# An encoder trunk: 64-row products in pairs, one gate moved, one norm in quarters

## The chip, the cores and the metric

The kernel runs on the 8 cores of one Trainium2 chip. Every core runs the same program on its own rows; the cores exchange nothing. The metric is device time in microseconds of the slowest core. A core has a matrix engine (TensorE, PE in the profile; PEld is its weight load), VectorE (DVE), ScalarE (ACT), GpSimd (POOL) and SyncE (SP, which issues the DMAs here). Matrix products write to PSUM, of 8 banks of 128 partitions with 512 f32 values each. All other on-chip data is in SBUF, also of 128 partitions.

## The reference

One sequence of 1024 tokens with 1024 features goes through two layers. Layer 0 mixes tokens with a gated unit (gMLP), layer 1 with attention over a window of two chunks of 64 tokens. Keys and values are computed once, after layer 0. Each layer also has a SwiGLU feed-forward part (FFN) with 2816 hidden columns. Every part is `h = h + post_norm(f(pre_norm(h)))`, with RMS norms. Cut to what matters:

```python
def gmlp_mixer(hn, w_in, b_in, ln_g, ln_b, w_s, b_s, w_out):
    z = jax.nn.gelu(hn @ w_in + b_in)
    u, v = jnp.split(z, 2, axis=-1)
    v = layer_norm(v, ln_g, ln_b)
    v = v.reshape(bsz, nb, 128, 8, 256)                  # blocks of 128 tokens, 8 groups
    ws = jnp.where(gmlp_block_mask()[None], w_s, 0)      # chunk 0 doesn't see chunk 1
    mixed = jnp.einsum('gij,bnjgd->bnigd', ws, v) + b_s.T[None, None, :, :, None]
    return (u * mixed.reshape(bsz, seq, 2048)) @ w_out

def shared_kv(h, kv_norm, w_kv, cos, sin):
    kv = rms_norm(h, kv_norm) @ w_kv                     # 1024 -> 256
    k, v = jnp.split(kv, 2, axis=-1)
    k = apply_rope(k.reshape(bsz, seq, 2, 64), cos, sin)
    ...                                                  # each chunk sees itself and the one before

def swiglu(hn, w_gate_up, w_down):
    gate, up = jnp.split(hn @ w_gate_up, 2, axis=-1)
    return (jax.nn.silu(gate) * up) @ w_down

for layer in range(2):
    if layer == 1: k_band, v_band = shared_kv(h, ...)
    h = h + rms_norm(mix(rms_norm(h, ...)), norm_mix_post[layer])
    h = h + rms_norm(swiglu(rms_norm(h, ...)), norm_ffn_post[layer])
```

## The kernel before

**Rows.** A core owns 128 tokens ("own"): its rows 64 to 127 are the second chunk of a mixing block, its rows 0 to 63 the first chunk of the next block. It also computes 64 more tokens ("halo"), the first chunk of the former block, through layer 0, since mixing and attention need the chunk before. Layer 1 runs on the own rows alone.

**Products.** f32 accuracy is made from three products of rounded parts: high rows by high weights, low rows by high weights, high rows by low weights. Weights come in 100 units of 1 MB (`raw`). ScalarE rounds a unit to its high part (`hi`, `WH`, L1035), VectorE subtracts for the low part (`lo`, `WL`, L1333; `half_lo` L1338 does half a unit). Four buffers of each exist. Rows are transposed on PE, then scaled and rounded by ScalarE (`xt_hi`, L1087), and VectorE makes their low part (`xt_lo`, L1350), into `XS` or, for the queries, `XQ`. PE's products on own rows are at L586, those on halo rows at L593. SyncE issues units in order, each once its `raw` buffer has been read; the unit U_O + 2 also waits for the rotated keys (`k_rot`).

**Order.** Each engine's list is written out by hand, and semaphores tie them together. Nothing reorders it.

**Mixing** (`mix`, L745) is called four times, once for two of the eight groups. Two products on 128 rows (L752) write bank MIX. Then two products on 64 rows and 64 output rows (L755), for the own rows' first chunk, write partitions 0 to 63 of bank MIX + 1, side by side. `gate` (L1465) adds the bias and multiplies by u with six VectorE operations (L1472), and `hidden_transposes` (L740 own, L742 halo) turns the result for the next product.

**FFN of layer 0.** Eleven blocks c of 256 hidden columns. ScalarE's list for a block is: round a unit, `silu` on own rows (with the halo rows' shift, L1102), `hidden_hi` of block c - 1 (copy of the transposed block, L1092), round the next unit, `halo_silu` (L1247). VectorE's list: split a unit, sum of the halo parts (L1556), own gate (L1558), `hidden_lo` of block c - 1, split the next unit, halo gate (L1566). PE transposes block c - 1 behind the products of block c, but block 0 in the middle of block 2 (c = 2), as the code below shows.

**Keys.** `keys` (L884) multiplies transposed rows `XK` by the raw f32 weights. For the halo, eight products over k, of 64 output rows and 256 columns, add up in partitions 0 to 63 of one bank. Six run before the first four transposes of own rows, two between these and the other four (`norm_transposes`, L718). `halo_keys` on VectorE (L1614) scales the rope table, then multiplies, copies the values and adds, straight from PSUM. Behind it on VectorE stand the low parts of `XQ`, a weight split and the own keys.

**Third norm** (n = 3, after attention). `residual` (L1394) makes the new `h_own` in two halves of 512 columns. PE transposes each half, four products each (L718), into banks TR and TR + 1. ScalarE makes the four high parts of a half, VectorE half a weight split and then the four low parts. While the norm is computed PE runs eleven products of no use (`keep_busy`, L882).

## Time and profile before

| what | value |
|---|---|
| median of 3 runs | 449.14 us (448.46 to 449.36) |
| profiled execution | 448.77 us, of which the span of the slowest core is 447.0 |
| spans of the 8 cores | 445.3 to 447.0 us |
| PE busy | 436.5 us, 98% |
| DVE, ACT busy | 339.7 us (76%), 281.2 us (63%) |
| one 128x512 product record, mean | 0.39 us |
| DMA | mean 247 GB/s |

An engine's share says how full it is, not what its work is worth. PE is busy at 98% and its records overlap: each is listed with the time until its own end, while the next has already started. What a product costs is thus the distance between starts. A timeline row merges equal neighbours: it gives the start of the first, the time to the end of the last, and their number. In brackets stands how long the engine had been idle before, and who released it. A row with PEld is the weight load ahead of a product.

### The profile page before, as it was taken

What the parts mean: (1) busy time and instruction counts of PE and PEld (TensorE: products, weight loads), DVE (VectorE), ACT (ScalarE), POOL (GpSimd) and SP (SyncE); (2) the same over time, 40 slices, a digit from 0 to 9 for tenths busy, and PEclk for the clock granted to TensorE, in tenths of its full rate; (3) what the DMA queues carried; (4) which work ended last, traced back from release to release, by engine and by line L of the source; (5) the groups of instructions that cost most, each with busy time, mean ns of one, the idle gap of its engine ahead of it and who ended that gap; (6) DMA issues with size and microseconds to landing.
All of it is one profiled execution on the core that took longest, in us unless ns stands there. A gap on an engine that the chain in (4) does not pass through costs nothing.

```text
span 447.0 us, 5380 instructions; the slowest of 8 cores (445.3 to 447.0 us)
## 1 busy us (share of the span) xinstructions
PE 436.5 (98%) x2054; PEld 350.6 (78%) x2054; DVE 339.7 (76%) x368; ACT 281.2 (63%) x339; POOL 31.2 (7%) x53
## 2 busy tenths in 40 slices
PE   8899999999999999999999999999999999999994
PEld 7688887777887787888888888877767788888883
DVE  2859689998646969666767645379887999999882
ACT  3788655554346787566565553385866987778751
POOL 3202020000010600000000000040000100000000
PEclk9999999999999999999999999999999999999998
DMA  8999979865642499866655656620899899999941
GB/s 198 340 345 335 327 267 266 298 224 191 207 180 94 158 290 301 287 235 229 241 188 196 239 226 244 225 95 0 248 309 350 308 309 329 348 338 345 345 160 47
DMA packets 16957, 110.19 MB, mean 247 GB/s; under 512 B 2506, under 2 KB 2506, under 8 KB 4388
## 3 DMA queue, kind: packets, MB, share of 16 engines
q1 hardware_dynamic: 16740, 109.78, 72.2%
q8 instruction: 16, 0.26, 0.2%
q10 hardware_dynamic: 192, 0.07, 0.1%
q14 instruction: 9, 0.07, 0.1%
HBM read 109.32 MB, written 0.52 MB: 246 GB/s over the span
## 4 chain that ended last, share of the span: by engine, by line
PE 85%; DVE 6%; DMA 4%; ACT 3%; issue 1%; POOL 0%; SPq 0%; DVEq 0%; POOLq 0%; ACTq 0%
PE ps L586 55%; PE ps L593 22%; DMA raw<-weights 4%; DVE WL L1333 2%; PE ps L740 2%; DVE XS L1350 1%; PE ps L742 1%; PE ps L718 1%; PE ps L755 1%; ACT WH L1035 1%; PE ps L887 1%; PE ps L752 1%; ACT prob L1287 1%; ACT XS L1087 1%; PE ps L955 0%
## 5 line engine op out<-in xcount | busy, mean ns | idle before, releaser
L1333 DVE TENSOR_TENSOR WL<-raw,WH 128x2048 fp32r<-128x2048 f32 x94 | 214.1, 2288 | 50.5 <-ACT WH L1035 49.7
L1035 ACT ACTIVATE WH<-raw 128x2048 fp32r<-128x2048 f32 x96 | 183.4, 1915 | 58.9 <-PE ps L586 53.0
L586 PE MATMUL ps<-WH,XS 128*128 128x512 f32 x480 | 121.1, 393 | 0.6 <-ACT WH L1128 0.5
L586 PEld LDWEIGHTS ps<-WH,XS 128*128 128x128 f32 x480 | 89.1, 188 | 19.9 <-ACT WH L1128 0.7
L586 PE MATMUL ps<-WL,XS 128*128 128x512 f32 x240 | 65.3, 391 | 1.1 <-DVE WL L1414 1.1
L586 PE MATMUL ps<-WH,HS 128*128 128x512 f32 x240 | 59.5, 390 | 0.0
L586 PEld LDWEIGHTS ps<-WL,XS 128*128 128x128 f32 x240 | 45.0, 188 | 11.6 <-DVE WL L1414 2.2
L586 PEld LDWEIGHTS ps<-WH,HS 128*128 128x128 f32 x240 | 44.9, 188 | 9.3
L593 PE MATMUL ps<-WH,XS 128*128 128x512 f32 x152 | 42.7, 400 | 0.1
L593 PE MATMUL ps<-WL,XS 128*128 128x512 f32 x152 | 41.4, 392 | 0.1
L593 PEld LDWEIGHTS ps<-WL,XS 128*128 128x128 f32 x152 | 28.3, 188 | 7.1 <-DVE WL L1333 1.4
L1102 ACT ACTIVATE shift<-ps 64x512 f32<-64x512 f32 x19 | 11.3, 595 | 34.7 <-PE ps L586 34.5
L593 PEld LDWEIGHTS ps<-WH,XS 128*128 128x128 f32 x152 | 27.5, 188 | 6.5 <-issue 0.8
L586 PE MATMUL ps<-WL,HS 128*128 128x512 f32 x120 | 32.3, 391 | 0.0
L586 PEld LDWEIGHTS ps<-WL,HS 128*128 128x128 f32 x120 | 22.4, 188 | 4.7
L593 PE MATMUL ps<-WH,HS 128*128 128x512 f32 x76 | 20.9, 396 | 0.0
L593 PE MATMUL ps<-WL,HS 128*128 128x512 f32 x76 | 20.3, 389 | 0.0
L593 PEld LDWEIGHTS ps<-WL,HS 128*128 128x128 f32 x76 | 14.3, 188 | 3.0
L593 PEld LDWEIGHTS ps<-WH,HS 128*128 128x128 f32 x76 | 13.9, 188 | 3.4 <-issue 0.8
L1092 ACT ACTIVATE HS<-ps 128x384 fp32r<-128x384 f32 (+2 forms) x26 | 12.7, 488 | 5.3 <-PE ps L742 5.3
L1226 ACT ACTIVATE u_own<-ps,h_rstd_o 128x256 f32<-128x256 f32 x22 | 10.4, 475 | 7.0 <-PE ps L586 6.7
L523 POOL TENSOR_SCALAR y_ms_h<-y_ssq_h 64x1 f32<-64x1 f32 x2 | 0.4, 185 | 202.8 <-ACT xn_halo L1056 202.8
(173 smaller groups left out, 423.3 us busy)
## 6 DMA issues: line engine op xcount, KB each, us to landing
raw<-weights SPq DMA_DIRECT2D x98, 1024.0 KB, 10.0
ln<-ln_gb SPq DMA_DIRECT2D x4, 512.0 KB, 15.6
g_post<-gains SPq DMA_DIRECT2D x4, 512.0 KB, 8.6
raw<-weights SPq DMA_DIRECT2D x2, 512.0 KB, 9.4
h_own<-x_own SPq DMA_DIRECT2D x1, 512.0 KB, 5.1
y<-xn_own SPq DMA_DIRECT2D x2, 256.0 KB, 2.1
h_halo<-x_halo SPq DMA_DIRECT2D x1, 256.0 KB, 6.9
ws<-ws_first SPq DMA_DIRECT2D x1, 256.0 KB, 20.8
```

The source lines that it names most:

```text
L586: mm = nc.tensor.matmul(dst, own_part(x, k, part), w[split(u) % NW][:, slot * width:(slot + 1) * width], start=k == first, stop=k == last)
L593: mm = nc.tensor.matmul(dst, x[:, k, P:2 * P], w[split(u) % NW][:, slot * width:(slot + 1) * width], start=k == first, stop=k == last)
L718: mm = nc.tensor.transpose(view[:, i, :], src[0:r, k * P:(k + 1) * P], ident[0:r, 0:r])
L740: mm = nc.tensor.transpose(dst[:, 0:P], u_own[r][:, i * P:(i + 1) * P], ident[:, :])
L742: mm = nc.tensor.transpose(dst[:, P:2 * P], u_pad[r][:, i * P:(i + 1) * P], ident[:, :])
L752: nc.tensor.matmul(ps[:, MIX, c], ws[:, g, :], v_own[:, g * GROUP:(g + 1) * GROUP], start=True, stop=True)
L755: mm = nc.tensor.matmul(ps[0:CHUNK, MIX + 1, c], ws[0:CHUNK, g, 0:CHUNK], v_next[s % 2][:, c], start=True, stop=True)
L1035: nc.scalar.activation(WH[split(i) % NW][:, :], raw[r][:, :], ACT.Copy).then_inc(w_hi, 1)
L1092: nc.scalar.activation(hid_hs(e, slice(0, tok)), view[..., 0:tok], ACT.Copy).then_inc(hs_hi, 1)
L1102: nc.scalar.activation(shift[e % 2][:, :], ps[HALO:P, 2 + j % 2, :], ACT.Copy).then_inc(shifted, 1)
L1226: nc.scalar.activation(u_own[c % 2][:, 0:256], ps[:, j % 2, 0:256], ACT.Silu, scale=h_rstd["o"][:, 0:1]).then_inc(act_own, 1)
L1333: nc.vector.tensor_tensor(WL[split(i) % NW][:, :], raw[RAW[i][0]][:, :], f(WH[split(i) % NW][:, :]), ALU.subtract).then_inc(w_lo, 1)
```

## The change

Five edits, in the diff below.

- `mix`: of the two 64-row products, the second now writes partitions 64 to 127 of bank MIX + 1 (`chunk(e)`). The gate reads it there.
- Halo keys: of the eight products, those with even k add up in partitions 0 to 63 and those with odd k in partitions 64 to 127. VectorE copies the upper half to SBUF (`kv_halo`), waits, adds the lower half, waits, and then does what it did, from SBUF.
- FFN of layer 0, block 1 alone: ScalarE's halo silu stands ahead of `hidden_hi` of block 0 and of a rounding, VectorE's halo gate ahead of `hidden_lo` of block 0 and of a split.
- Third norm: the first half of `h_own` is made in two quarters, with a semaphore each. PE's first two transposes wait for the first quarter, the other two for the second; ScalarE's high parts are released two by two.
- The first half's four transposes there go to banks 2 and 3, two to a bank, instead of one bank.

```diff
+    kv_halo = sb("kv_halo", [HALO, 2 * P], at=at_uh + 3 * KB)
...
-        return [(ps[:, TR + q, :].rearrange("p (k t) -> p k t", k=KT // 2), slice(q * KT // 2, (q + 1) * KT // 2))
-                for q in (own_halves(n) if n else range(2))]
+        banks = [(ps[:, TR + q, :].rearrange("p (k t) -> p k t", k=KT // 2), slice(q * KT // 2, (q + 1) * KT // 2))
+                 for q in (own_halves(n) if n else range(2))]
+        if n == 3:
+
+            banks[0] = (ps[:, 2:4, :].rearrange("p b (k t) -> p (b k) t", t=2 * P)[:, :, 0:P], banks[0][1])
+        return banks
...
+                    elif n == 3 and q == 0:
+                        pe.wait_ge(quarter_new, 1)
                     else:
                         pe.wait_ge(h_new, Y_BEFORE[n, t] + q + 1)
                     for i, k in enumerate(range(ks.start, ks.stop)):
+                        if n == 3 and q == 0 and i == 2:
+                            mm.then_inc(quarter_tr, 1)
+                            pe.wait_ge(h_new, Y_BEFORE[n, t] + 1)
                         mm = nc.tensor.transpose(view[:, i, :], src[0:r, k * P:(k + 1) * P], ident[0:r, 0:r])
                     mm.then_inc(x_tr, 1)
...
-                    mm = nc.tensor.matmul(ps[0:CHUNK, MIX + 1, c], ws[0:CHUNK, g, 0:CHUNK], v_next[s % 2][:, c], start=True, stop=True)
+                    mm = nc.tensor.matmul(ps[chunk(e), MIX + 1, c], ws[0:CHUNK, g, 0:CHUNK], v_next[s % 2][:, c], start=True, stop=True)
...
-            halo_keys = ps[0:CHUNK, 2 + S_KV % 2, 0:2 * P]
+            def keys_of_halo(ks):
+                r = RAW[U_KV][0]
+                for k in ks:
+                    mm = nc.tensor.matmul(ps[chunk(k % 2), 2 + S_KV % 2, 0:2 * P], XK[:, k, P:TOK], raw[r][:, k * 2 * P:(k + 1) * 2 * P],
+                                          start=k < 2, stop=k >= KT - 2)
+                return mm
...
-            keys(range(6), slice(P, TOK), halo_keys, 0, KT - 1)
+            keys_of_halo(range(6))
             norm_transposes(2, "o", [0])
-            keys(range(6, KT), slice(P, TOK), halo_keys, 0, KT - 1).then_inc(keys_halo, 1)
+            keys_of_halo(range(6, KT)).then_inc(keys_halo, 1)
             norm_transposes(2, "o", [1])
             pe.wait_ge(xk_ready, 1)
...
+                elif n == 3 and q == 0:
+                    act.wait_ge(quarter_tr, 1)
                 else:
                     act.wait_ge(x_tr, XT_BEFORE[n, t] + q + 1)
...
+                    if n == 3 and q == 0 and i == 2:
+                        act.wait_ge(x_tr, XT_BEFORE[n, t] + 1)
                     nc.scalar.activation(dst[:, i, :], view[:, i, :], ACT.Copy, scale=gain_t[:, GAIN[n, t], k:k + 1]).then_inc(x_hi, 1)
...
                     silu(layer, c)
+                    if layer == 0 and c == 1:
+                        halo_silu(c)
                     if c >= 1:
                         hidden_hi(H_F[layer] + c - 1)
                     hi(base + 2 * c + 1 + NW)
-                    if layer == 0:
+                    if layer == 0 and c != 1:
                         halo_silu(c)
...
-                for c in ([slice(0, D)] if t == "h" else [half_of(o) for o in own_halves(n)]):
+                columns = [slice(0, D)] if t == "h" else [half_of(o) for o in own_halves(n)]
+                if n == 3:
+
+                    columns = [slice(0, BANK // 2), slice(BANK // 2, BANK), columns[1]]
+                for i, c in enumerate(columns):
                     dst = xn_own if n == 4 else h_tile[t]
                     nc.vector.scalar_tensor_tensor(out=dst[:, c], in0=tmp[t][:, c], scalar=y_rstd[t][:, 0:1], in1=h_tile[t][:, c],
-                                                   op0=ALU.mult, op1=ALU.add).then_inc(h_new, 1)
+                                                   op0=ALU.mult, op1=ALU.add).then_inc(quarter_new if n == 3 and i == 0 else h_new, 1)
...
-                    for rows_u, dst, bank in ((slice(CHUNK, P), u_own, MIX), (slice(0, CHUNK), u_halo, MIX), (slice(0, CHUNK), u_own, MIX + 1)):
-                        op = nc.vector.scalar_tensor_tensor(out=dst[s % 2][rows_u, c], in0=ps[rows_u, bank, c], scalar=bs_t[rows_u, g:g + 1],
+                    for rows_u, dst, rows_m, bank in ((chunk(1), u_own, chunk(1), MIX), (chunk(0), u_halo, chunk(0), MIX), (chunk(0), u_own, chunk(e), MIX + 1)):
+                        op = nc.vector.scalar_tensor_tensor(out=dst[s % 2][rows_u, c], in0=ps[rows_m, bank, c], scalar=bs_t[rows_u, g:g + 1],
...
+            def halo_gate(c):
+                r = c % 2
+                dve.wait_ge(act_halo, N_V + N_U + c + 1)
+                nc.vector.scalar_tensor_tensor(out=u_halo[r][:, 0:256], in0=u_halo[r][:, 256:BANK], scalar=h_rstd["h"][:, 0:1],
+                                               in1=u_halo[r][:, 0:256], op0=ALU.mult, op1=ALU.mult).then_inc(hidden, 1)
+
...
+                    if layer == 0 and c == 1:
+                        halo_gate(c)
                     if c >= 1:
                         hidden_lo(e - 1)
                     lo(base + 2 * c + 1 + NW)
-                    if layer == 0:
-                        dve.wait_ge(act_halo, acts + c + 1)
-                        nc.vector.scalar_tensor_tensor(out=u_halo[r][:, 0:256], in0=u_halo[r][:, 256:BANK], scalar=h_rstd["h"][:, 0:1],
-                                                       in1=u_halo[r][:, 0:256], op0=ALU.mult, op1=ALU.mult).then_inc(hidden, 1)
+                    if layer == 0 and c != 1:
+                        halo_gate(c)
...
-                table, rows_k = rope_h[0:CHUNK, :, :], ps[0:CHUNK, 2 + S_KV % 2, 0:2 * P]
+                table, both, rows_k = rope_h[0:CHUNK, :, :], ps[:, 2 + S_KV % 2, 0:2 * P], kv_halo[:, :]
                 scale_table("h", table, 1)
                 dve.wait_ge(keys_halo, 1)
+                nc.vector.tensor_copy(rows_k, both[chunk(1), :]).then_inc(keys_moved, 1)
+                dve.wait_ge(keys_moved, 1)
+                nc.vector.tensor_tensor(rows_k, both[chunk(0), :], rows_k, ALU.add).then_inc(keys_moved, 1)
+                dve.wait_ge(keys_moved, 2)
                 products(rows_k[:, 0:P], ka_halo[0:CHUNK, :], kb_halo[0:CHUNK, :], table, NKV, k_prod)
```

VectorE in blocks 1 and 2 of layer 0's FFN, before. `WL` rows are weight splits, `HS` rows `hidden_lo` of block 0, `u_halo_79` is block 1's halo buffer, and `u_halo_78` block 2's.

```order
L1333 TENSOR_TENSOR WL_61<-raw_52,WH_57 128x2048
L1556 TENSOR_TENSOR u_halo_79<-ps,shift_96 64x512
L1558 SCALAR_TENSOR_TENSOR u_own_77<-ps,h_rstd_o,u_own_77 128x256
L1406 TENSOR_TENSOR HS<-ps,HS 128x2x128
L1408 TENSOR_TENSOR HS<-ps,HS 128x2x64
L1333 TENSOR_TENSOR WL_62<-raw_53,WH_58 128x2048
L1566 SCALAR_TENSOR_TENSOR u_halo_79<-u_halo_79,h_rstd_h 64x256
L1333 TENSOR_TENSOR WL_59<-raw_54,WH_55 128x2048
L1556 TENSOR_TENSOR u_halo_78<-ps,shift_95 64x512
```

The same place of VectorE's list after:

```order
L1356 TENSOR_TENSOR WL_61<-raw_52,WH_57 128x2048
L1589 TENSOR_TENSOR u_halo_79<-ps,shift_97 64x512
L1591 SCALAR_TENSOR_TENSOR u_own_77<-ps,h_rstd_o,u_own_77 128x256
L1574 SCALAR_TENSOR_TENSOR u_halo_79<-u_halo_79,h_rstd_h 64x256
L1433 TENSOR_TENSOR HS<-ps,HS 128x2x128
L1435 TENSOR_TENSOR HS<-ps,HS 128x2x64
L1356 TENSOR_TENSOR WL_62<-raw_53,WH_58 128x2048
L1356 TENSOR_TENSOR WL_59<-raw_54,WH_55 128x2048
L1589 TENSOR_TENSOR u_halo_78<-ps,shift_96 64x512
```

The halo gate of block 1 (the row that reads `h_rstd_h`) moved ahead of the two `HS` rows and a split. ScalarE in the same blocks, before, where `WH` rows are roundings and the `HS` row is the copy of block 0:

```order
L1035 ACTIVATE WH_57<-raw_52 128x2048
L1102 ACTIVATE shift_96<-ps 64x512
L1226 ACTIVATE u_own_77<-ps,h_rstd_o 128x256
L1092 ACTIVATE HS<-ps 128x2x192
L1035 ACTIVATE WH_58<-raw_53 128x2048
L1247 ACTIVATE u_halo_79<-u_halo_79,h_rstd_h 64x256
L1035 ACTIVATE WH_55<-raw_54 128x2048
```

The same place of ScalarE's list after:

```order
L1052 ACTIVATE WH_57<-raw_52 128x2048
L1123 ACTIVATE shift_97<-ps 64x512
L1247 ACTIVATE u_own_77<-ps,h_rstd_o 128x256
L1270 ACTIVATE u_halo_79<-u_halo_79,h_rstd_h 64x256
L1113 ACTIVATE HS<-ps 128x2x192
L1052 ACTIVATE WH_58<-raw_53 128x2048
L1052 ACTIVATE WH_55<-raw_54 128x2048
```

Here the halo silu (`u_halo_79`) moved ahead of the copy and a rounding. VectorE at the halo keys, between the own rows' `XK` and the low parts of `XQ`, before:

```order
L1338 TENSOR_TENSOR WL_61<-raw_51,WH_57 128x1024
L1611 TENSOR_SCALAR rope_h<-rope_h,h_rstd_h 64x64
L1597 TENSOR_TENSOR ka_halo<-ps,rope_h 64x128
L1598 TENSOR_TENSOR kb_halo<-ps,rope_h 64x2x32
L1599 TENSOR_TENSOR kb_halo<-ps,rope_h 64x2x32
L1619 TENSOR_SCALAR val_89<-ps,h_rstd_h 64x128
L1605 TENSOR_TENSOR krot_halo<-ka_halo,kb_halo 64x2x32
L1606 TENSOR_TENSOR krot_halo<-ka_halo,kb_halo 64x2x32
L1350 SCALAR_TENSOR_TENSOR XQ<-ps,gain_t,XQ 128x128 x8
```

The same place of VectorE's list after:

```order
L1361 TENSOR_TENSOR WL_61<-raw_51,WH_57 128x1024
L1644 TENSOR_SCALAR rope_h<-rope_h,h_rstd_h 64x64
L1651 COPY kv_halo<-ps 64x256
L1653 TENSOR_TENSOR kv_halo<-ps,kv_halo 64x256
L1630 TENSOR_TENSOR ka_halo<-kv_halo,rope_h 64x128
L1631 TENSOR_TENSOR kb_halo<-kv_halo,rope_h 64x2x32
L1632 TENSOR_TENSOR kb_halo<-kv_halo,rope_h 64x2x32
L1656 TENSOR_SCALAR val_89<-kv_halo,h_rstd_h 64x128
L1638 TENSOR_TENSOR krot_halo<-ka_halo,kb_halo 64x2x32
L1639 TENSOR_TENSOR krot_halo<-ka_halo,kb_halo 64x2x32
L1373 SCALAR_TENSOR_TENSOR XQ<-ps,gain_t,XQ 128x128 x8
```

Two operations are new, the copy out of PSUM and the sum, and the products behind them read `kv_halo`.

## Rows read from the trace of the kernel before

**Rows 1.** Page, part 4: shares of the chain that ended last.
```profile
PE 85%; DVE 6%; DMA 4%; ACT 3%; issue 1%; POOL 0%; SPq 0%; DVEq 0%; POOLq 0%; ACTq 0%
```

**Rows 2.** Timeline of PE, 71.4 to 74 us (start, length, engine, line, idle).
```profile
71.68 1.02 PE L752 MATMUL ps<-v_own,ws 128*128 128x256 f32 x4
...
72.64 1.07 PE L755 MATMUL ps<-v_next,ws 64*64 64x256 f32 x4
```

**Rows 3.** Timeline of PE, 327.2 to 329.4 us.
```profile
327.26 1.08 PE L955 MATMUL ps<-pT,val 128*64 128x256 f32 x8
...
328.28 1.10 PE L938 MATMUL ps<-kT,qT 64*64 64x128 f32 x32
```

**Rows 4.** Timeline, 296.5 to 308 us: halo keys and transposes.
```profile
298.60 2.80 PE L887 MATMUL ps<-raw,XK 128*64 128x256 f32 x12
...
300.56 1.41 DVE L1400 SCALAR_TENSOR_TENSOR h_own<-t_own,y_rstd_o,h_own 128x512 f32<-128x512 f32 x2 [0.22 <-POOL y_rstd_o L531]
...
301.36 0.42 PEld L718 LDWEIGHTS ps<-ident,h_own 128*128 128x128 f32 x4 [0.41 <-DVE h_own L1400]
...
301.94 1.08 PE L887 MATMUL ps<-raw,XK 128*64 128x256 f32 x4
...
302.95 0.66 PE L718 MATMUL ps<-ident,h_own 128*128 128x128 f32 x4
```

**Rows 5.** Timelines, 140 to 192 us: FFN blocks 1 and 2, layer 0.
```profile
165.10 0.68 DVE L1556 TENSOR_TENSOR u_halo<-ps,shift 64x512 f32<-64x512 f32 x1
...
168.72 1.07 PE L586 MATMUL ps<-WL,XS 128*128 128x512 f32 x4
...
169.81 0.47 DVE L1566 SCALAR_TENSOR_TENSOR u_halo<-u_halo,h_rstd_h 64x256 f32<-64x256 f32 x1
...
170.43 0.30 PE L740 MATMUL ps<-ident,u_own 128*128 128x128 f32 x1 [0.64 <-DVE u_halo L1566]
...
176.13 0.47 DVE L1566 SCALAR_TENSOR_TENSOR u_halo<-u_halo,h_rstd_h 64x256 f32<-64x256 f32 x1
...
180.00 0.27 PE L740 MATMUL ps<-ident,u_own 128*128 128x128 f32 x1
```

**Rows 6.** Timelines, 296.5 to 324 us: DVE's run behind the last transposes.
```profile
303.65 0.69 DVE L1370 TENSOR_TENSOR XK<-ps,gain_t 128x512 f32<-128x512 f32 x1 [0.90 <-PE ps L718]
...
305.39 0.24 DVE L1611 TENSOR_SCALAR rope_h<-rope_h,h_rstd_h 64x64 f32<-64x64 f32 x1
...
305.66 0.28 DVE L1597 TENSOR_TENSOR ka_halo<-ps,rope_h 64x128 f32<-64x128 f32 x1
...
308.86 2.62 PEld L586 LDWEIGHTS ps<-WH,XQ 128*128 128x128 f32 x12 [0.38 <-DVE XQ L1350]
...
321.90 0.41 DVE L1598 TENSOR_TENSOR qb<-ps,rope_o 128x256 f32<-128x256 f32 x1
```

**Rows 7.** Timeline, 306 to 324 us: the load that own keys release.
```profile
312.18 0.81 SPq L444 DMA_DIRECT2D raw<-weights  x2
...
319.17 1.92 ACT L1035 ACTIVATE WH<-raw 128x2048 fp32r<-128x2048 f32 x1 [1.34 <-DMA raw<-weights]
```

**Rows 8.** Timeline, 337 to 360 us: third norm.
```profile
345.85 1.41 DVE L1400 SCALAR_TENSOR_TENSOR h_own<-t_own,y_rstd_o,h_own 128x512 f32<-128x512 f32 x2 [0.24 <-POOL y_rstd_o L531]
...
347.19 1.22 DVE L1338 TENSOR_TENSOR WL<-raw,WH 128x1024 fp32r<-128x1024 f32 x1
...
348.53 1.12 DVE L1350 SCALAR_TENSOR_TENSOR XS<-ps,gain_t,XS 128x128 fp32r<-128x128 f32 x4
...
351.88 0.77 PEld L586 LDWEIGHTS ps<-WH,XS 128*128 128x128 f32 x4 [0.50 <-DVE XS L1350]
```

**Rows 9.** Timelines, 78.9 to 84.3 us: a gate and its transposes.
```profile
79.09 0.47 DVE L1472 SCALAR_TENSOR_TENSOR u_own<-ps,bs_t,u_own 64x256 f32<-64x256 f32 x1
...
83.37 0.27 PE L740 MATMUL ps<-ident,u_own 128*128 128x128 f32 x1
```

**Rows 10.** Windows at the end (us, busy per engine, clock, DMA).
```profile
442.00:447.00 5.00, 0.00 (x0) 0.00 (x0) 2.25 (x4) 0.03 (x1) 0.82 (x2) 0.64 0.28 105
```

5 lines of the change are left out of this document (3 added, 2 removed).

## The prediction

> **What bounds the kernel now.** Read first the chain that ended last: 85% of it is PE, 6% DVE, 4% DMA and 3% ACT [rows 1]. TensorE works through one list of matrix products, so an edit is worth what it takes out of that list, or out of a stretch where PE stands and waits. The timelines then show, for each place the change touches, whether PE or another engine ends last there. Four places count, and I take them in the order of time.
>
> **Mixing, 72 to 110 us: pairs.** Before each mixing step PE runs two full 128-row products (L752) and then two 64-row products (L755). Each f32 product is two records. Records overlap in these rows, so their slot is read from rows of different length: twelve keys records of the same 256 columns take 2.80 us and four take 1.08, so one record more costs (2.80 - 1.08) / 8 = 0.215 us [rows 4]. Four full records of mixing take 1.02 us and the four 64-row ones just as long, 1.07 us [rows 2]. So they run one behind another, although each uses a quarter of the array. Now the second product writes partitions 64 to 127. The nearest rows for this are L955, 64-column products whose outputs alternate between the two partition halves as the new ones do: eight records take 1.08 us, the time in which four keys records of the same size run where all write the lower half [rows 3, 4]. L938, with 64x64 tiles like the new products, packs even better: 32 records of 128 columns in 1.10 us [rows 3]. So four records need two slots instead of four, and a mixing step gets 2 x 0.215 = 0.43 us shorter. There are four steps: **-1.72 us**. The bounds are 0 (no overlap) and -1.72 (two cannot overlap further).
>
> The Trainium skill speaks against this: "TensorE: Matmul & The Clock Gate", the section on packing small matmuls, says that a weight load overlaps running matmuls only if it goes to other row groups. The two new products share their rows, so by that rule this term would be near nothing and the total that of the first rival. L955 shares its rows too and overlaps all the same [rows 3], so this trace does not follow the rule.
>
> Does the saving stay? DVE is nearly full here, so I look at the narrowest wait: gate 0 ends at 79.56 and its transposes start at 83.37 [rows 9], 3.8 us of room. By the last step PE is 1.72 us earlier at most, so 2.1 us are left even if DVE does not move at all. The gate's six operations keep their sizes.
>
> **Layer 0's FFN, block 1: the gate.** PE's group at 168.72 has four records in 1.07 us; with 0.39 us for the last (the mean of such a record in the table of the page) the slot is about 0.227, so its place ends at 169.63. The transposes come at 170.43, when DVE's halo gate (169.81 to 170.28) is done [rows 5]: 0.80 us of PE lost. (The row calls 0.64 idle because it lets the last product run on to its end.) Now ScalarE's halo silu and DVE's halo gate stand before the hidden copy and the weight split. The halo sum ends at 165.78 [rows 5]; add a silu and a gate of about 0.5 us each and the gate ends near 166.8, 2.8 us before PE wants it. **-0.80 us.** What goes late instead: ScalarE's copy of hidden block 0 (from 165.3 to about 166.2), then its weight rounding and DVE's split, about 0.95 us each, and block 2's halo gate by some 0.6 us. That gate ended at 176.60 against transposes at 180.00 [rows 5]; 3.4 us of room less 0.6 and 0.8 leaves 2.0. The split that is late is for the second unit of block 3, which PE does not reach for 4 us. Bounds: -0.80 and 0.
>
> **Halo keys, 298.6 to 309 us.** The eight keys products for the halo now alternate between halves. The first six fill time in which PE would wait anyway: the transposes behind them, at 301.36, were released by DVE's new h_own [rows 4]. 12 records become 6 slots and nothing starts earlier. The last two stand between the two groups of transposes, 301.94 to 302.95; h_own's second half is there by 301.97 (300.56 + 1.41), so two slots less bring the second transposes 0.43 us forward. These release DVE (0.90 us idle on PE, then 303.65), which from there on runs without a hole to the last XQ split, for which PE waits until 308.86 [rows 6]. So PE is not the bound in this stretch; DVE is, and DVE gets more work: the copy of 64x256 out of PSUM, and the sum of the halves, each with a wait on the one before. No row has just these. A 128x256 operation reading PSUM takes 0.41 us; a dependent operation starts 0.03 us after its forerunner ends (305.39 + 0.24, then 305.66) [rows 6]. Value taken: 2 x 0.44 = +0.88. From below, the 64x128 operation at 0.28 gives 0.62 [rows 6]; from above, a 64x256 operation at 0.47 gives 1.00 [rows 9]. A gain is excluded, as both are added. Net: +0.88 - 0.43 = **+0.45 us** (+0.19 to +0.57; +0.88 if keys do not pair).
>
> Is it paid to the end? Yes, by my reading: the same DVE run goes on to the own keys, whose end lets SP issue the next weights at 312.18; ScalarE waits for their landing until 319.17 and only then turns to the exponentials [rows 7]. So both PE's list and the load move by the same 0.45 us.
>
> **Third norm, 345.9 to 351.9 us: quarters.** ScalarE gets its first transposed quarter about 0.5 us sooner. But PE's last wait here is for XS's second low part, at 351.88, and DVE makes it: residual, half a split (347.19 to 348.41), XS low part (348.53), the other half, the last XS part [rows 8]. ScalarE's earlier values can remove only the small hole before 348.53. The residual gets a third operation: 256 against 128 columns cost 0.41 against 0.28 [rows 6], so 0.13 per 128 columns and some 0.14 fixed per operation. DVE follows its own work with some 0.08 us of overlap, so the XS part would start at 347.19 + 0.14 + 1.22 - 0.08 = 348.47 instead of 348.53: **-0.06 us** (-0.2 to +0.15).
>
> **Sum.** -1.72 - 0.80 + 0.45 - 0.06 = -2.13 us. The profiled execution took 448.77 us (span 447.0 and 1.8 around it), so it would take 446.6. It lies 0.37 below the median of 449.14; from the median the forecast is 447.0 us. With the bounds of each term it runs from 446.5 to 448.2, where the gate or a mixing step yields only part.
>
> **Rivals.**
> *Pairs do not overlap.* Same row group, 64x64 tiles that each want their weights at once. For it: the old 64x64 products had no overlap at all [rows 2], though all went to one half. Against: L955 and L938 [rows 3]. Then -0.80 + 0.88 - 0.06 = +0.02: 449.2 us, no change. This is the outcome which that rule of the Trainium skill would give.
> *The gate's wait only changes its name.* ScalarE's chain behind the earlier silu is later by 0.95 us; were a split or hidden copy needed at once, most of the 0.80 would return. For it: ScalarE was idle only because it waited for those transposes. Against: the room computed above. 447.8 us.
> *Slower: TensorE's clock falls around the halo keys.* PE's pause before the first transposes grows from 0.41 us by 6 x 0.215 = 1.29 to 1.7 us, and two more short ones follow by 309. The granted clock at the end of the kernel averages 0.64 over 5 us without a matmul [rows 10]; at levels 1.0 and 0.5 that is 3.6 us low, so it stayed high for 1.4 us at least. If PE's some 6.3 us of work up to 308.86 ran at 1.2 instead of 2.4 GHz, that would add up to 6.3 less 1.5 of waits, 4.8 us: 451.8 us. It decides from 2.1 us of such work on. Against: the pause is hardly longer than what the clock outlasted there.
>
> **How the numbers follow.** Forecast 0.78; no pairs 0.09; gate returned 0.08; clock 0.04; something unseen 0.01. The range 446.0 to 448.8 takes in the forecast's bounds with 0.4 us of spread below, and the second rival, and leaves out the first and third. About 0.2% (0.9 us) is what a measurement of this kernel can tell from none. Nearly all of the forecast and the second rival is below 448.2: faster 0.85. The first rival and a little of the forecast: same 0.10. The rest, slower 0.05.
>
> **What would show it.** Right: L755's row in mixing lasts about 0.64 us instead of 1.07, four times; no wait on the halo gate near 170; the two added DVE operations within 0.9 us, the wait for XQ at PE about 0.9 us instead of 0.38; the last wait in the third norm still on XS's low part. Wrong: four records of a mixing pair starting one by one; a granted clock below 1.0 between 298 and 310 us; a new PE wait on a weight split in blocks 2 to 4; PE's exponentials wait no later than before although own keys are.

## The result: 447.1 us, against 447.0 forecast

| | before | after |
|---|---|---|
| time, median of six runs (lowest) | 448.87 us (448.46) | 447.14 us (446.82) |
| ratio after to before, 95% interval | | 0.9955 (0.9944 to 0.9966) |
| profiled execution, and its slowest core's span | 448.77, 447.0 us | 446.82, 445.0 us |
| PE, DVE, ACT busy | 436.5, 339.7, 281.2 us | 432.8, 341.1, 281.1 us |

The change makes the kernel 0.45% faster, about 2 us. In some executions one die, or both, runs at a lower granted clock and takes some per cent longer, as one of the six of after did (484.24 us); the ratios leave these out. PE is busy 3.7 us less, for a span shorter by 2.0; 1.4 us of DVE work came in. PE still makes 86% of the chain that ended last, 85% before [rows 1].

**Mixing.** The timelines of PE and its weight loads in after (start, length, engine, line, operation, count; in brackets idle time before and who ended it):

```profile
71.84 1.02 PE L763 MATMUL ps<-v_own,ws 128*128 128x256 f32 x4
72.79 0.65 PE L766 MATMUL ps<-v_next,ws 64*64 64x256 f32 x4
...
73.37 1.20 PE L599 MATMUL ps<-WH,XS 128*128 128x512 f32 x4
...
72.79 0.19 PEld L766 LDWEIGHTS ps<-v_next,ws 64*64 64x64 f32 x4 [0.33 <-issue]
```

The four records of the 64-row products last 0.65 us instead of 1.07 [rows 2], and the next product starts 0.58 us behind their start. Record by record, they start in pairs: two at 72.79, 0.007 us apart, and two at 73.06; in before each starts at least 0.21 us behind the one ahead. All four weight loads lie within 0.19 us (0.62 in before), so the loads for the two column halves overlap although they use the same 64 rows. All four mixing steps show the same 0.65.

**Block 1 of layer 0's FFN.** PE and DVE in after:

```profile
164.76 0.48 DVE L1574 SCALAR_TENSOR_TENSOR u_halo<-u_halo,h_rstd_h 64x256 f32<-64x256 f32 x1 [0.18 <-ACT u_halo L1270]
...
166.94 4.49 DVE L1356 TENSOR_TENSOR WL<-raw,WH 128x2048 fp32r<-128x2048 f32 x2 [1.17 <-ACT WH L1052]
...
167.17 1.08 PE L592 MATMUL ps<-WL,XS 128*128 128x512 f32 x4
168.08 0.27 PE L751 MATMUL ps<-ident,u_own 128*128 128x128 f32 x1
...
175.07 0.47 DVE L1574 SCALAR_TENSOR_TENSOR u_halo<-u_halo,h_rstd_h 64x256 f32<-64x256 f32 x1
...
177.65 0.27 PE L751 MATMUL ps<-ident,u_own 128*128 128x128 f32 x1
```

The halo gate (L1574) now ends at 165.24, and the transposes at 168.08 have no bracket: PE did not wait, where it stood until 170.43 before [rows 5]. The gate of block 2 ends at 175.54 and its transposes start at 177.65, 2.1 us of room. The line at 166.94 is where the late work shows: DVE waits 1.17 us for ScalarE's rounding, but no PE wait follows from it: the gain is kept, as gate_alone shows below.

**Halo keys.** PE, DVE, SyncE's queue (SPq) and ScalarE in after, and two windows over the pauses (us, busy time of PE, PEld, DVE, ACT and POOL, granted clock, DMA share, GB/s):

```profile
298.97 0.66 PE L729 MATMUL ps<-ident,h_own 128*128 128x128 f32 x4 [1.24 <-DVE h_own L1427]
299.56 0.65 PE L904 MATMUL ps<-raw,XK 128*64 128x256 f32 x4
300.14 0.66 PE L729 MATMUL ps<-ident,h_own 128*128 128x128 f32 x4
...
302.57 0.24 DVE L1644 TENSOR_SCALAR rope_h<-rope_h,h_rstd_h 64x64 f32<-64x64 f32 x1
302.85 0.43 DVE L1651 COPY kv_halo<-ps 64x256 f32<-64x256 f32 x1
303.31 0.42 DVE L1653 TENSOR_TENSOR kv_halo<-ps,kv_halo 64x256 f32<-64x256 f32 x1
303.76 0.28 DVE L1630 TENSOR_TENSOR ka_halo<-kv_halo,rope_h 64x128 f32<-64x128 f32 x1
...
306.91 2.59 PEld L592 LDWEIGHTS ps<-WH,XQ 128*128 128x128 f32 x12 [1.25 <-DVE XQ L1373]
...
310.23 0.81 SPq L450 DMA_DIRECT2D raw<-weights  x2
...
317.21 1.92 ACT L1052 ACTIVATE WH<-raw 128x2048 fp32r<-128x2048 f32 x1 [1.36 <-DMA raw<-weights]
...
297.00:303.00 6.00, 4.76 (x31) 3.41 (x28) 5.19 (x9) 5.60 (x15) 1.81 (x5) 1.00 0.01 3
303.00:309.00 6.00, 5.18 (x23) 4.02 (x22) 5.93 (x18) 1.52 (x3) 0.00 (x0) 1.00 0.00 0
```

The four key records between the transposes take 0.65 us instead of 1.08 [rows 4]. From the start of the copy (L1651) to the first of the old operations (L1630) are 0.91 us: that is the added DVE work. XQ's last low part is late by it, and the weight load at 306.91 waits 1.25 us instead of 0.38 [rows 6]. The two lines of windows give the granted clock in the column before the DMA share: 1.00 in both, although PE idled 1.24 us in one pause and 0.82 in the next (ahead of the first XQ product that waits).

**Third norm.** DVE and the weight loads in after:

```profile
343.88 1.54 DVE L1427 SCALAR_TENSOR_TENSOR h_own<-t_own,y_rstd_o,h_own 128x256 f32<-128x256 f32 x3 [0.24 <-POOL y_rstd_o L537]
345.34 1.22 DVE L1361 TENSOR_TENSOR WL<-raw,WH 128x1024 fp32r<-128x1024 f32 x1
346.48 1.12 DVE L1373 SCALAR_TENSOR_TENSOR XS<-ps,gain_t,XS 128x128 fp32r<-128x128 f32 x4
...
348.65 1.12 DVE L1373 SCALAR_TENSOR_TENSOR XS<-ps,gain_t,XS 128x128 fp32r<-128x128 f32 x4
...
349.82 0.76 PEld L592 LDWEIGHTS ps<-WH,XS 128*128 128x128 f32 x4 [0.43 <-DVE XS L1373]
```

The residual is three operations in 1.54 us instead of two in 1.41, and DVE has no hole before L1373. From the residual's start to the weight load that waits for XS there are 5.94 us, and 6.03 before (345.85 to 351.88) [rows 8].

### The profile page after: what moved, and what is told of

Read it like the earlier page. It is cut to its first block, busy times and chain, and to the rows that moved or that the text cites. A ratio compares the mean times of both kernels' runs of the same rounds, so it can differ in the third digit from the quotient of the medians.

```text
span 445.0 us, 5383 instructions; the slowest of 8 cores (442.4 to 445.0 us)
## 1 busy us (share of the span) xinstructions
PE 432.8 (97%) x2054; PEld 348.6 (78%) x2054; DVE 341.1 (77%) x371; ACT 281.1 (63%) x339; POOL 33.4 (7%) x53
## 4 chain that ended last, share of the span: by engine, by line
PE 86%; DVE 5%; DMA 4%; ACT 3%; issue 1%; POOL 0%; SPq 0%; DVEq 0%; POOLq 0%; ACTq 0%
PE ps L592 56%; PE ps L599 23%; DMA raw<-weights 4%; DVE WL L1356 2%; PE ps L751 1%; PE ps L753 1%; PE ps L729 1%; PE ps L763 1%; ACT prob L1310 1%; ACT xn_own L1082 1%; DVE h_own L1427 1%; PE ps L766 1%; DVE XS L1373 1%; PE ps L972 0%; ACT XS L1108 0%
```

## Experiments

Eleven kernels were run, each in five rounds beside the kernel before. One median cannot tell 0.1 us, so I also read the traces of all eight cores. The table gives the start of six products, each taken from the start of the first 64-row product in mixing (which precedes every saving), as the mean over the cores, less the same number of before. These differences follow one another along PE's list, so the first column at which a number changes names the place of the cost. In the first four columns the cores of a kernel agree within about 0.1 us. In the last two they spread, by 0.6 us in before and by 1.3 to 1.4 us in no_key_pairs and two_dve_ops, each time because one load lands late on some cores (see "Behind the keys"). A difference of 0.1 or 0.2 us there is not the change's.

| us against before | block 1's transposes | second transposes of the keys | first XQ product that waits | scores | layer 1, first product | last product | ratio of times (95%) |
|---|---|---|---|---|---|---|---|
| after | -2.54 | -3.00 | -2.14 | -2.12 | -2.09 | -2.22 | 0.9955 (0.9944 to 0.9966) |
| mix_alone | -1.74 | -1.74 | -1.75 | -1.75 | -1.72 | -1.72 | 0.9968 (0.9955 to 0.9980) |
| gate_alone | -0.79 | -0.83 | -0.84 | -0.83 | -0.91 | -0.91 | 0.9981 (0.9972 to 0.9990) |
| keys_alone | -0.01 | -0.44 | +0.42 | +0.43 | +0.37 | +0.37 | 1.0007 (0.9998 to 1.0016) |
| quarters_alone | -0.01 | -0.01 | -0.02 | -0.02 | -0.05 | -0.17 | 1.0000 (0.9991 to 1.0009) |
| two_dve_ops | -0.02 | -0.02 | +0.88 | +0.88 | +0.94 | +0.88 | 1.0025 (1.0015 to 1.0035) |
| no_key_pairs | -2.55 | -2.59 | -2.59 | -2.59 | -2.53 | -2.65 | 0.9938 (0.9924 to 0.9951) |
| key_columns | -2.53 | -2.99 | -2.75 | -2.74 | -2.72 | -2.78 | 0.9949 (0.9935 to 0.9963) |
| exps_first | -2.53 | -2.99 | -2.75 | -2.73 | -2.88 | -3.02 | 0.9948 (0.9932 to 0.9964) |
| low_first | -2.55 | -3.01 | -2.77 | -2.76 | -2.78 | -1.39 | 0.9973 (0.9960 to 0.9986) |
| low_first_late | -2.54 | -3.00 | -2.76 | -2.74 | -2.63 | -2.06 | 0.9962 (0.9948 to 0.9976) |
| both | -2.53 | -2.98 | -2.74 | -2.73 | -2.87 | -2.25 | none: only two of its runs are comparable (446.21 and 447.00 us) |

### The four parts, one at a time

**mix_alone**: the pair in mixing, and where the gate reads it.

```diff
-                    mm = nc.tensor.matmul(ps[0:CHUNK, MIX + 1, c], ws[0:CHUNK, g, 0:CHUNK], v_next[s % 2][:, c], start=True, stop=True)
+                    mm = nc.tensor.matmul(ps[chunk(e), MIX + 1, c], ws[0:CHUNK, g, 0:CHUNK], v_next[s % 2][:, c], start=True, stop=True)
```

> The kernel before with the mixing pairs alone. Theory (each of the four steps loses two slots of 0.215 us and nothing gives it back): PE's products behind the four steps start 0.43, 0.86, 1.29 and 1.72 us earlier than before, and the kernel is 1.72 us faster, ratio 0.9962. Rival (DVE, nearly full in this stretch, takes part of it back): PE's starts move less from step to step, and a wait on a gate or a split shows on PE between 75 and 125 us; the gain is then under 1.3 us.

Measured: behind the four steps PE is 0.43, 0.88, 1.31 and 1.74 us earlier, -1.74 us from block 1 on and -1.72 at the last product; nothing is given back. The prediction's first rival, pairs that do not overlap, falls, and so does the one named here.

**gate_alone**: the halo silu and the halo gate of block 1 ahead of the hidden copies and splits. Here VectorE's part; ScalarE's list is changed as in the whole change.

```diff
+                    if layer == 0 and c == 1:
+                        halo_gate(c)
                     if c >= 1:
                         hidden_lo(e - 1)
                     lo(base + 2 * c + 1 + NW)
-                    if layer == 0:
-                        dve.wait_ge(act_halo, acts + c + 1)
-                        nc.vector.scalar_tensor_tensor(out=u_halo[r][:, 0:256], in0=u_halo[r][:, 256:BANK], scalar=h_rstd["h"][:, 0:1],
-                                                       in1=u_halo[r][:, 0:256], op0=ALU.mult, op1=ALU.mult).then_inc(hidden, 1)
+                    if layer == 0 and c != 1:
+                        halo_gate(c)
```

> The kernel before with the moved halo silu and halo gate of block 1 alone. Theory: PE's second transposes of layer 0's FFN start 0.8 us earlier and everything behind keeps this; 0.8 us faster, ratio 0.9982. Rival (the chain behind the earlier silu gives it back): a wait on a split or on a hidden copy in blocks 2 to 4, and under 0.4 us gained.

Measured: -0.79 at block 1's transposes, -0.83 at the keys, -0.91 at the end. The wait did not take another name.

**keys_alone**: the halo keys as pairs, with the copy and the sum of the halves.

```diff
+                    mm = nc.tensor.matmul(ps[chunk(k % 2), 2 + S_KV % 2, 0:2 * P], XK[:, k, P:TOK], raw[r][:, k * 2 * P:(k + 1) * 2 * P],
+                                          start=k < 2, stop=k >= KT - 2)
...
+                nc.vector.tensor_copy(rows_k, both[chunk(1), :]).then_inc(keys_moved, 1)
+                dve.wait_ge(keys_moved, 1)
+                nc.vector.tensor_tensor(rows_k, both[chunk(0), :], rows_k, ALU.add).then_inc(keys_moved, 1)
+                dve.wait_ge(keys_moved, 2)
```

> The kernel before with the halo keys in pairs, their copy and their sum alone. Theory (DVE, not PE, is the bound from the last transposes to XQ): the second transposes start 0.43 us earlier, but PE's wait for XQ ends 0.45 us later than before and the kernel is 0.45 us slower, ratio 1.0010. Rival (the shorter PE list counts, the two operations are hidden): 0.4 us faster.

Measured: PE is 0.44 us earlier at the second transposes and 0.42 later at XQ, a swing of 0.86 us for the two DVE operations. They cost more than the pairs bring by the traces; the times (1.0007, 0.9998 to 1.0016) do not tell it from nothing.

**quarters_alone**: the third norm's residual in quarters, with the waits and the two banks that go with it (not shown).

```diff
+                if n == 3:
+
+                    columns = [slice(0, BANK // 2), slice(BANK // 2, BANK), columns[1]]
```

> The kernel before with the third norm's quarters alone. Theory (DVE's own work, not ScalarE, ends last there): ScalarE's high parts start 0.5 us earlier, PE's last wait in the norm ends 0.06 us earlier, time unchanged within 0.2 us. Rival (the norm's chain runs through ScalarE): 0.4 to 0.5 us faster.

Measured: -0.05 at the first product of layer 1, -0.17 at the last, too little for the times to tell. The four alone add up to -2.17 us at the scores, and together they bring -2.12. At the last product the sum is -2.43 against -2.22. Nearly all of these 0.2 us is the late load: with each core's lateness (its time from qT's copy to the first exponential, less 3.30 us) taken off, the two are -2.28 and -2.25.

### The halo keys, taken apart

**two_dve_ops**: before, with the copy and a sum as in keys_alone, but the keys stay in one half, and what the two operations write is not used. It prices the DVE work alone.

```diff
+                nc.vector.tensor_copy(kv_halo[:, :], rows_k).then_inc(keys_moved, 1)
+                dve.wait_ge(keys_moved, 1)
+                nc.vector.tensor_tensor(kv_halo[:, :], rows_k, kv_halo[:, :], ALU.add).then_inc(keys_moved, 1)
+                dve.wait_ge(keys_moved, 2)
```

> The kernel before with two VectorE operations more in the halo keys, a copy of 64x256 out of PSUM and a sum of 64x256 with a wait behind each, whose result is not used; PE's list is as before. Theory (this stretch is VectorE's, and its length is paid to the end): the second transposes as before, PE's wait for XQ ends 0.88 us later, the load that waits for the rotated keys is issued 0.88 us later, and the kernel is 0.88 us slower, ratio 1.0020. Rival (part of it is absorbed between there and the third norm): later by 0.88 at XQ, by less than 0.5 at the third norm and at the end.

Timelines of DVE and of the weight loads in two_dve_ops:

```profile
305.90 0.42 DVE L1619 COPY kv_halo<-ps 64x256 f32<-64x256 f32 x1
306.35 0.42 DVE L1621 TENSOR_TENSOR kv_halo<-ps,kv_halo 64x256 f32<-64x256 f32 x1
306.80 0.28 DVE L1598 TENSOR_TENSOR ka_halo<-ps,rope_h 64x128 f32<-64x128 f32 x1
...
309.99 2.15 PEld L587 LDWEIGHTS ps<-WH,XQ 128*128 128x128 f32 x10 [1.27 <-DVE XQ L1351]
```

From L1619 to L1598 are 0.90 us, and PE's wait for XQ grows by 0.89, from 0.38 to 1.27. All of it is paid at the end: +0.88. DVE is the bound in this stretch, one for one, and the rival falls.

**no_key_pairs**: after, with the halo keys as before.

```diff
-            keys_of_halo(range(6))
+            keys(range(6), slice(P, TOK), halo_keys, 0, KT - 1)
...
-                nc.vector.tensor_copy(rows_k, both[chunk(1), :]).then_inc(keys_moved, 1)
-                dve.wait_ge(keys_moved, 1)
-                nc.vector.tensor_tensor(rows_k, both[chunk(0), :], rows_k, ALU.add).then_inc(keys_moved, 1)
-                dve.wait_ge(keys_moved, 2)
```

> The changed kernel with the halo keys as before (no pairs, no copy, no sum). Theory (the key pairs are the one part that costs): PE's wait for XQ ends 0.45 us earlier than in the changed kernel, 2.6 us earlier than before; 446.3 us, ratio 0.9942. Rival (the parts overlap, keys don't matter beside the others): as the changed kernel, ratio 0.9955.

Measured: 0.45 us ahead of after at XQ and 0.43 at the last product. The weight load waits 0.38 us for XQ again, as in before:

```profile
308.20 2.59 PEld L591 LDWEIGHTS ps<-WH,XQ 128*128 128x128 f32 x12 [0.38 <-DVE XQ L1366]
```

**key_columns**: after, but the halves of the array take the two halves of the key columns (keys and values) instead of even and odd k. PE has pairs all the same, and there is nothing left to add.

```diff
-                    mm = nc.tensor.matmul(ps[chunk(k % 2), 2 + S_KV % 2, 0:2 * P], XK[:, k, P:TOK], raw[r][:, k * 2 * P:(k + 1) * 2 * P],
-                                          start=k < 2, stop=k >= KT - 2)
+                    for e in range(2):
+                        mm = nc.tensor.matmul(ps[chunk(e), 2 + S_KV % 2, e * P:(e + 1) * P], XK[:, k, P:TOK],
+                                              raw[r][:, (2 * k + e) * P:(2 * k + e + 1) * P], start=k == 0, stop=k == KT - 1)
...
+                nc.vector.tensor_scalar(val[1][chunk(0), :], ps[chunk(1), 2 + S_KV % 2, P:2 * P], h_rstd["h"][:, 0:1], None, ALU.mult).then_inc(proj_free, 1)
```

> The changed kernel with another pairing of the halo keys: for each k one product of the 128 key columns into partitions 0 to 63 and one of the 128 value columns into partitions 64 to 127, so there is nothing to copy or to add. Theory: 32 records of 128 columns in pairs take as long as 16 of 256 in pairs, the second transposes start 0.43 us earlier than in the kernel before's own time (after the other parts), and VectorE does no more than before: 0.86 us faster than the changed kernel, 446.0 us, ratio 0.9935. Rival (twice as many records and weight loads cost PE the pairing's gain): the two k between the transposes take as long as in the kernel before, and the time is that of the kernel without key pairs.

The transposes came early as expected (-2.99), so the rival falls, but XQ is only 0.61 us ahead of after and 0.16 ahead of no_key_pairs. DVE and the weight loads in key_columns:

```profile
303.99 0.28 DVE L1630 TENSOR_TENSOR ka_halo<-ps,rope_h 64x128 f32<-64x128 f32 x1
...
304.57 0.35 DVE L1652 TENSOR_SCALAR val<-ps,h_rstd_h 64x128 f32<-64x128 f32 x1
...
305.22 2.16 DVE L1373 SCALAR_TENSOR_TENSOR XQ<-ps,gain_t,XQ 128x128 fp32r<-128x128 f32 x8
...
307.43 1.69 PEld L591 LDWEIGHTS ps<-WH,XQ 128*128 128x128 f32 x8 [0.61 <-DVE XQ L1373]
```

XQ's low parts start at 305.22, 1.23 us behind the first key operation (L1630). In before this stretch took 1.00 (305.66 to 306.66): the value operation (L1652), which reads the upper half, starts a tenth later and the low parts behind it another tenth. DVE's whole run, from the start of XK's last gain to the end of XQ's last low part, is 5.16 us in before, 6.02 in after and 5.40 in key_columns, the same on all eight cores. 6.02 - 5.40 = 0.62 is just what XQ gained against after; the missing 0.24 is those holes. So the bound was right and the size too large by the holes. Why they open is not shown, but the first stands in mixing's gate too. There the last of the six operations reads the upper half since the change: in before it starts 0.07 us ahead of the end of the operation before it, in after and mix_alone 0.01 us behind, and a gate takes 2.87 us instead of 2.76. PE does not wait there, so it costs nothing. Against after and no_key_pairs the time itself is within what the runs can tell.

### Behind the keys: what do the exponentials wait for?

The prediction read one core: ScalarE waited for the weights of unit U_O+2, whose load the own keys release, until 319.17, and "only then" came to the exponentials [rows 7]. **exps_first** takes key_columns and puts the exponentials of the first two blocks ahead of that rounding.

```diff
-            hi(U_O + 2)
             exps(0, 0)
             exps(0, 1)
+            hi(U_O + 2)
```

> key_columns (mixing pairs, one gate, own keys' column halves without the added DVE operations, quarters) with one move on ScalarE: the exponentials of the first two score blocks are made ahead of the weight rounding of unit U_O+2, which waits for the load that the end of the own keys released. Theory (the load that own keys release ends last on the way to the exponentials): in key_columns ScalarE waits about 1.3 us for this load; the exponentials now wait for the scores instead, and everything behind them comes about 0.6 us earlier, up to the end of the kernel, ratio to before near 0.9935 and about 0.6 us below key_columns. Rival (the load only changes who waits for it): PE needs the weights of U_O+2 at the same time as before, the rounding and its split now end later, and less than 0.2 us is gained; PE then shows a wait on that unit's weights in the output projection.

ScalarE in key_columns, then in exps_first (the slowest core of each):

```profile
315.78 0.60 ACT L1304 ACTIVATE qT<-ps 128x512 f32<-128x512 f32 x1 [0.58 <-PE ps L941]
317.22 1.91 ACT L1052 ACTIVATE WH<-raw 128x2048 fp32r<-128x2048 f32 x1 [0.84 <-DMA raw<-weights]
...
319.14 0.35 ACT L1310 ACTIVATE prob<-ps,a_neg 128x128 f32<-128x128 f32 x1
```

```profile
316.28 0.60 ACT L1304 ACTIVATE qT<-ps 128x512 f32<-128x512 f32 x1 [0.58 <-PE ps L941]
319.46 0.21 ACT L1308 ACTIVATE a_snk<-a_off 128x4 f32<-128x4 f32 x1 [2.58 <-DVE a_off L1680]
319.57 0.35 ACT L1310 ACTIVATE prob<-ps,a_neg 128x128 f32<-128x128 f32 x1
```

With the load out of the way ScalarE waits 2.58 us for a_off, which DVE makes from the row maxima, and the first exponential starts 3.29 us behind the start of qT's copy instead of 3.36. On all eight cores of exps_first this distance is 3.29 or 3.30 us. The cores of before:

| core | 0 | 1 | 2 | 3 | 4 | 5 | 6 | 7 |
|---|---|---|---|---|---|---|---|---|
| load of U_O+2, issue to landing, us | 6.97 | 4.90 | 5.24 | 6.73 | 5.50 | 6.49 | 6.72 | 5.38 |
| qT's copy to the first exponential, us | 3.85 | 3.30 | 3.30 | 3.64 | 3.29 | 3.40 | 3.61 | 3.29 |
| mixing to layer 1's first product, us | 275.23 | 274.68 | 274.68 | 275.00 | 274.64 | 274.75 | 274.98 | 274.69 |

So there are two bounds. Where the load lands within some 5.5 us, the softmax of DVE and PE ends last, at 3.3 us. Where it takes 6.5 us and more, the load ends last, and what it is late by comes out whole at layer 1: the last row less the one above is 271.35 to 271.40 us on every core. In exps_first, without the load in the way, the last row is 271.92 to 271.98 on all eight.

The expected 0.6 us is thus right for a late core and wrong for the mean. In key_columns the lateness is 0 to 0.64 us, 0.19 in the mean; what came is 0.16 at layer 1 and 0.24 at the last product. The rival had the size for the mean (less than 0.2), but not the reason: PE shows no new wait in the output projection. The metric is the slowest core, so the load does count: in before and in all ten other kernels with the load ahead of the exponentials, the slowest core of the profiled execution is one on which it is late, by 0.05 to 1.40 us. The times (0.9948 against 0.9949) cannot show it; their intervals are 0.7 us to either side, and the cores differ by 1.2 us already when mixing starts (71.41 to 72.64 in before).

### The third norm: low parts first

**low_first**: key_columns, with XS's low parts on DVE ahead of the two halves of the weight split, so that PE's last wait for XS goes.

```diff
+            xt_lo(3, "o", 0)
+            xt_lo(3, "o", 1)
             half_lo(U_G1 + 1, 0)
-            xt_lo(3, "o", 0)
             half_lo(U_G1 + 1, 1)
-            xt_lo(3, "o", 1)
```

> As key_columns, and in the third norm VectorE makes both low parts of XS before the two halves of the weight split. Theory (VectorE's order there hides what the quarters give): both low parts are done 1.1 us earlier, PE no longer waits for the second one, and its first product of the second unit's low weights starts 0.2 to 0.4 us earlier than in key_columns; 0.3 us faster. Rival (the split becomes what ends last): PE waits for the low weights instead and the time is the same or up to 0.3 us longer.

Timelines of DVE, POOL, weight loads and PE in low_first:

```profile
345.09 1.13 DVE L1373 SCALAR_TENSOR_TENSOR XS<-ps,gain_t,XS 128x128 fp32r<-128x128 f32 x4 [0.65 <-ACT XS L1108]
346.37 1.13 DVE L1373 SCALAR_TENSOR_TENSOR XS<-ps,gain_t,XS 128x128 fp32r<-128x128 f32 x4 [0.15 <-ACT XS L1108]
347.41 2.35 DVE L1361 TENSOR_TENSOR WL<-raw,WH 128x1024 fp32r<-128x1024 f32 x2
347.66 2.15 POOL L533 TENSOR_SCALAR h_ms_o<-h_ssq_o,h_ms_o 128x1 f32<-128x1 f32 x1 [0.43 <-ACT xn_own L1069]
350.48 6.70 DVE L1356 TENSOR_TENSOR WL<-raw,WH 128x2048 fp32r<-128x2048 f32 x3 [0.71 <-POOL h_rstd_o L536]
...
349.82 0.77 PEld L591 LDWEIGHTS ps<-WL,XS 128*128 128x128 f32 x4 [0.51 <-DVE WL L1361]
352.82 0.76 PEld L591 LDWEIGHTS ps<-WL,XS 128*128 128x128 f32 x4 [0.38 <-DVE WL L1356]
357.72 0.41 PE L750 MATMUL ps<-ident,u_own 128*128 128x128 f32 x2 [0.97 <-DVE u_own L1591]
```

It loses 1.4 us at the last product against key_columns, where the theory had 0.3 us gained and the rival up to 0.3 lost. The wait for XS is gone, and waits for weight splits and for the gate took its place: 0.51, 0.38 and 0.97 us. DVE idles 0.65 and 0.15 us for ScalarE's high parts (the half splits had filled just this time), and 0.71 for h_rstd. That comes late because POOL's L533, an operation on 128x1 numbers, took 2.15 us; in key_columns it takes 0.26:

```profile
348.02 0.77 POOL L528 TENSOR_SCALAR h_ms_o<-h_ssq_o 128x1 f32<-128x1 f32 x1 [4.17 <-ACT xn_own L1069]
348.96 0.26 POOL L533 TENSOR_SCALAR h_ms_o<-h_ssq_o,h_ms_o 128x1 f32<-128x1 f32 x1 [0.17 <-POOL h_ms_o L528]
```

**low_first_late**: low_first, with DVE's wait for the norm's root behind the next splits instead of ahead of them.

```diff
-            dve.wait_ge(h_root, TILE[3, "o"] + 1)
             for i in range(2, NW):
                 lo(U_G1 + i)
+            dve.wait_ge(h_root, TILE[3, "o"] + 1)
```

> key_columns, and in the third norm VectorE makes XS's low part ahead of the two halves of the weight split, as in low_first, but its wait on the norm's root stands behind the three splits instead of ahead of them. Theory (low_first lost 0.97 us at the weights behind because POOL's small operation of the norm took 2.15 us beside VectorE's splits, and VectorE stood in its queue for it): VectorE no longer stands there, the wait of 0.97 us at PE for the last weight split of this stretch is below 0.3, and the kernel is 1.0 to 1.5 us faster than low_first, about level with key_columns (0 to 0.3 us faster). Rival (VectorE simply has as much work as time here, whatever the order): the wait at PE stays above 0.6 us, and the time within 0.3 us of low_first.

DVE, POOL and PE in low_first_late:

```profile
345.57 2.40 DVE L1373 SCALAR_TENSOR_TENSOR XS<-ps,gain_t,XS 128x128 fp32r<-128x128 f32 x8 [0.65 <-ACT XS L1108]
347.89 2.35 DVE L1361 TENSOR_TENSOR WL<-raw,WH 128x1024 fp32r<-128x1024 f32 x2
348.13 2.15 POOL L533 TENSOR_SCALAR h_ms_o<-h_ssq_o,h_ms_o 128x1 f32<-128x1 f32 x1 [0.43 <-ACT xn_own L1069]
350.16 6.69 DVE L1356 TENSOR_TENSOR WL<-raw,WH 128x2048 fp32r<-128x2048 f32 x3
350.37 2.48 POOL L536 TENSOR_TENSOR h_rstd_o<-h_ms_o,half 128x1 f32<-128x1 f32 x1
...
357.39 0.41 PE L750 MATMUL ps<-ident,u_own 128*128 128x128 f32 x2 [0.45 <-DVE u_own L1591]
```

DVE no longer stands for POOL, and PE's wait for the gate falls from 0.97 to 0.45 us, but the kernel is only 0.67 us faster than low_first at the last product, and 0.7 slower than key_columns. DVE's idle time between the residual and this gate settles what is lost where. It is the same on all cores of a kernel within 0.02 us: 0.11 in key_columns, 1.51 in low_first, 0.80 in low_first_late. Against key_columns that is 1.40 and 0.69 us, and the last product is late by 1.39 and 0.72, or by 1.43 and 0.63 with the lateness of the load in attention taken off. So half of the loss was POOL, half is DVE's wait for ScalarE's high parts, and what DVE stands there the kernel takes longer, within 0.06 us. My theory had the half of POOL and missed the other.

**both**: the moves of exps_first and low_first_late together.

> The two moves together: exponentials first and XS's low part first with the late wait on the root. If the two theories hold, the gains add: 0.6 to 0.9 us below key_columns, ratio to before 0.9925 to 0.9935, the fastest kernel here. If either rival holds, it is no faster than the better one of exps_first and low_first_late.

It was to be the fastest kernel here and is not. It is 0.77 us behind exps_first at the last product, as low_first_late is behind key_columns (0.72), so the second move's loss carries over whole. By the traces the best versions are exps_first (-3.02 us) and key_columns (-2.78), against -2.22 for after. By the times all of exps_first, key_columns and no_key_pairs beat before by 0.5 to 0.6%, and none can be told from after, whose interval overlaps theirs.

## Why the prediction was right, step by step

- **The time:** the forecast of 447.0 us starts from the median of three runs, 449.14. The median of six is 448.87, from which the same -2.13 gives 446.7. So the agreement within 0.1 us is in part luck; what was forecast is the change, and the medians give -1.73 for it, the profiled executions -1.95 and the traces -2.22. One bound was added up wrongly: the terms' own bounds give 446.6 to 449.9, not 446.5 to 448.2.
- **Mixing, -1.72:** measured -1.74 (alone) with L766 at 0.65 us against 0.64 foretold. The two steps of reasoning, that the old pair had no overlap and that L955 shows how halves of the array overlap, both hold. The rule that the prediction quotes from the Trainium skill ("TensorE: Matmul & The Clock Gate", packing small matmuls), that a load overlaps running matmuls only if it goes to other row groups, is not followed here: the loads share their rows and take 0.19 us together, and the products start in pairs. That the rule would leave this saving near nothing was the prediction's own reading.
- **Does it stay?** Yes: -1.74 at block 1, -1.72 at the end. The gate's six operations kept their sizes, but a gate as a whole takes 0.11 us more, out of 3.8 us of room.
- **Gate of block 1, -0.80:** measured -0.79 there and -0.83 at the keys. The gate was foretold to end near 166.8 in the time of before, 165.1 less mixing's saving; it ended at 165.24. The room at block 2 was foretold as 2.0 us and is 2.1.
- **Halo keys, +0.45:** measured +0.42. Both terms hold: -0.44 for the transposes and +0.86 to +0.88 for the two operations. The lower bound for the two operations (0.62) was not reached.
- **Third norm, -0.06:** -0.05 at the first product of layer 1, -0.09 by the distance from the residual to PE's last wait, -0.17 at the end. The size is near nothing; the last wait is still on XS.
- **Sum, -2.13:** the traces say -2.12 at the scores and -2.22 at the last product.
- **The clock rival** named the right risk and falls: PE idled 1.24 us (1.70 for its weight loads) before the first transposes and 0.82 before XQ, and the granted clock stayed at 1.00, the level of 2.4 GHz.
- **The step that missed:** "ScalarE waits for their landing until 319.17 and only then turns to the exponentials". This was read on one core and holds on four of the eight of before; on the other four the softmax ends last, 3.3 us behind qT's copy. The forecast did not suffer, since load and softmax both hang on the same DVE run and moved by the same 0.45 us. For a change to the load alone it misleads, as in my forecast for exps_first: 0.6 us, which only a late core gains, against 0.16 in the mean at layer 1.

## What to carry to other kernels

Here two products that each fill a quarter of the array cost one slot when their outputs lay in different partition halves, and two when not; look for a row of the same trace that already does so before believing or doubting it. But where another engine bounds the stretch, the pairs' price on that engine decides: here 0.43 us saved on PE cost 0.86 on DVE, and splitting the columns instead of the sum leaves 0.24 of it. Before taking a wait that one core shows as the bound, look at the others: in before a load that landed late on half of them moved their end by up to 0.6 us. Before reordering a full engine, count its idle time between two fixed points: in the third norm that count gave the change of the whole kernel within 0.06 us.

## What the runs showed of the hardware

- POOL's small operations wait for DVE's splits. In low_first (core 0) L533 begins at 347.44, inside a split, and ends at 349.59; the pair of splits ends at 349.54. In low_first_late it is 350.29 against 350.24, in key_columns L528 347.65 against 347.60. Elsewhere the same two operations take 0.26 us (L533) and 0.19 (L528). I had not reckoned with it. The Trainium skill ("SBUF — State Buffer", "Who interferes with whom") has the rule: of a VectorE operation with two SBUF inputs and a GpSimd operation that reads SBUF, the second to start waits for the first to end. The trace agrees. Whether such an operation gets in between two splits in a row differs: L533 waited for both, but L536 in low_first_late began at 350.37, inside the first of three, and ended at 352.85, 0.41 us behind that split's end (352.44) and in the middle of the next. What decides this is not shown.
- The load of unit U_O+2 does not land alike. From issue to landing it took 4.6 to 5.7 us on about half of the cores and 6.3 to 7.8 on the others, in every kernel; on the slowest core of before and of after it was 6.97 and 6.96. Of the cores 0 and 1, 2 and 3, 4 and 5, 6 and 7 it is never both that take over 6 us, and in 49 of the 52 pairs of the thirteen traces exactly one. Why is not shown.
- Of two VectorE operations without a wait between them the second starts some 0.07 us before the first ends (mixing's gate in before). Where it reads partitions 64 to 127 and writes 0 to 63, it started 0.01 us (mixing's gate, after) and 0.04 us (key_columns) behind the end instead.
- A dependent DVE operation that reads what the one before has just written starts 0.03 us behind its end, in both added waits (302.85 + 0.43, then 303.31; 303.31 + 0.42, then 303.76).
